# Two MLPs on one core: another place for the four units of up-weights in the orders of ScalarE, VectorE and SyncE

### What does this kernel compute?

```python
def first_block(...):
    ...
    hn = rmsnorm(x, mlp_norm_g)
    hid = jnp.square(jax.nn.relu(jnp.einsum('bsd,df->bsf', hn, w_up)))      # first MLP, M1
    x = x + jnp.einsum('bsf,fd->bsd', hid, w_down)

def second_block(x, c, ctx, c_ctx, w_mod, b_mod, ...):
    mod_x = (jax.nn.silu(c) @ w_mod[l] + b_mod[l])[:, None, :]             # the sums over "wm"
    mod_c = jax.nn.silu(c_ctx) @ w_mod[l] + b_mod[l]
    ...
    y_x = _sq_relu_mlp(_modulate(x, g_pre_mlp[l], sh2, sc2), w_mlp_in[l], w_mlp_out[l])  # second MLP, M2
    x = x + gt2 * _rmsnorm(y_x, g_post_mlp[l])

def _sq_relu_mlp(h, w1, w2):
    return jnp.square(jax.nn.relu(h @ w1)) @ w2
```

### What does the change do?

On ScalarE, VectorE and SyncE, unit 1 is handled in one piece behind p5, unit 2 behind p3's weights, unit 3 as before, and unit 0 of the next chunk behind the weights of p5 and p2, and on VectorE behind the addition of p7 too. In chunk 0 the rest of the first part of h (`part_low(b, 0, "p1")`) stands ahead of the weight sum (`second_sum`); in the other chunks the order of these two is unchanged. The tables that place the modulation sums follow: chunk 0 has 13 sums instead of 15, chunks 1 and 2 have 23 each as before, chunk 3 has 5 instead of 3. SyncE's loads of the weights and of `wm` are put in the new order. Nothing is computed otherwise than before.

```diff
--- before.py
+++ after.py
@@ -103,10 +103,10 @@
 NT_1, NT_2, NT_CTX, NT_3, NT_4 = 0, 4, 8, 10, 14
 MOD_TILES, CTX_TILES = 6 * KT, 2 * KT
 MOD_SUMS = MOD_TILES + CTX_TILES
-MOD_AFTER = (("s2", 1), ("+p2", 1), ("p6w", 1), ("p6", 1), ("s4", 1), ("u2", 2), ("p4w", 1), ("p4", 1), ("+p6", 1),
-             ("p3w", 1), ("p3", 1), ("+p4", 2), ("p1w", 2), ("p1", 1), ("s3", 1), ("+p3", 1), ("p7w", 1), ("p7", 1),
-             ("u3", 1), ("u0", 1))
-MOD_FIRST = (("top", 2), ("p1w", 3), ("u2", 4), ("p1", 1), ("s3", 1), ("p7w", 1), ("p7", 1), ("u3", 1), ("u0", 1))
+MOD_AFTER = (("s2", 1), ("+p2", 1), ("p6w", 1), ("p6", 1), ("s4", 1), ("p4w", 1), ("p4", 1), ("+p6", 1),
+             ("p3w", 1), ("u2", 2), ("p3", 1), ("+p4", 2), ("p1w", 2), ("p1", 1), ("s3", 1), ("+p3", 1), ("p7w", 1),
+             ("p7", 1), ("u3", 1), ("p5w", 1))
+MOD_FIRST = (("top", 2), ("p1w", 3), ("u2", 2), ("p1", 1), ("s3", 1), ("p7w", 1), ("p7", 1), ("u3", 1), ("p5w", 1))
 
 
 def mod_sums(i, name):
@@ -725,35 +725,35 @@
                 mods = wm_upto if b is M1 else (lambda i, name: None)
                 for i in range(NCH):
                     if i:
+                        mods(i, "s2")
                         up_half(b, i, 2)
-                        mods(i, "s2")
-                        mods(i, "p6")
-                        mods(i, "u2")
-                        up_half(b, i, 3)
-                        mods(i, "p4w")
+                        mods(i, "s4")
                         if i < FAST:
                             load_b11(b, i)
-                            mods(i, "p3w")
+                            mods(i, "+p6")
                             load_b22(b, i)
                         else:
-                            mods(i, "p3w")
+                            mods(i, "+p6")
                             plain_unit(b, 0, 2)
                             plain_unit(b, 0, 3)
+                        mods(i, "p3w")
+                        up_half(b, i, 3)
+                        mods(i, "p3")
+                        mods(i, "+p4")
                     if i < FAST:
                         if i:
-                            mods(i, "+p4")
-                        mods(i, "p1")
-                        mods(i, "p7w")
+                            mods(i, "p1w")
+                        mods(i, "+p3" if i else "s3")
                         load_b21(b, i)
-                        mods(i, "u3")
+                        mods(i, "p7")
                         up_half(b, i + 1, 0)
-                        mods(i, "u0")
-                        up_half(b, i + 1, 1)
+                        mods(i, "p5w")
                         if i + 1 < FAST:
                             load_b12(b, i + 1)
                         else:
                             plain_unit(b, 0, 0)
                             plain_unit(b, 0, 1)
+                        up_half(b, i + 1, 1)
                 for e in range(UQ):
                     plain_unit(b, 1, e)
 
@@ -1233,19 +1233,19 @@
                     if i:
                         relu_2(b, i - 1, 7)
                         part_high(b, i - 1, "p2")
-                        up_high(b, i, 1, [0])
                         part_high(b, i - 1, "p5")
-                        up_high(b, i, 1, [1])
                     relu_2(b, i, 0)
                     if i:
+                        up_high(b, i, 1)
                         down_high(b, i - 1, "p6")
                         part_high(b, i - 1, "p6")
                     relu_2(b, i, 1)
-                    up_high(b, i, 2)
                     if i:
                         down_high(b, i - 1, "p4")
                         part_high(b, i - 1, "p4")
                         down_high(b, i - 1, "p3")
+                    up_high(b, i, 2)
+                    if i:
                         part_high(b, i - 1, "p3")
                     relu_2(b, i, 2)
                     if 0 < i < FAST:
@@ -1261,9 +1261,9 @@
                         relu_2(b, i, 4)
                         up_high(b, i, 3)
                         relu_2(b, i, 5)
-                        up_high(b, i + 1, 0)
                         down_high(b, i, "p5")
                         down_high(b, i, "p2")
+                        up_high(b, i + 1, 0)
                         relu_2(b, i, 6)
                     else:
                         up_high(b, i, 3)
@@ -2496,11 +2496,10 @@
                     if i:
                         part_low(b, i - 1, "p2")
                         h_sum(b, i - 1, "s1b")
-                        up_low(b, i, 1, [0])
                         part_low(b, i - 1, "p5")
-                        up_low(b, i, 1, [1])
                         h_sum(b, i - 1, "s2")
                         mods(i, "s2")
+                        up_low(b, i, 1)
                         add_product(b, i - 1, "p2")
                         mods(i, "+p2")
                         down_low(b, i - 1, "p6")
@@ -2509,9 +2508,6 @@
                         mods(i, "p6")
                         h_sum(b, i - 1, "s4")
                         mods(i, "s4")
-                    up_low(b, i, 2)
-                    mods(i, "u2")
-                    if i:
                         down_low(b, i - 1, "p4")
                         mods(i, "p4w")
                         part_low(b, i - 1, "p4")
@@ -2520,6 +2516,9 @@
                         mods(i, "+p6")
                         down_low(b, i - 1, "p3")
                         mods(i, "p3w")
+                    up_low(b, i, 2)
+                    mods(i, "u2")
+                    if i:
                         part_low(b, i - 1, "p3")
                         mods(i, "p3")
                     if i == FAST:
@@ -2530,13 +2529,16 @@
                             did(ins, kept_merged if m else merge_step)
                     if i:
                         add_product(b, i - 1, "p4")
+                        mods(i, "+p4")
                     if i < FAST:
                         if i:
-                            mods(i, "+p4")
                             down_low(b, i, "p1")
                             mods(i, "p1w")
-                        second_sum(b, i)
+                        if i:
+                            second_sum(b, i)
                         part_low(b, i, "p1")
+                        if i == 0:
+                            second_sum(b, i)
                         mods(i, "p1")
                         h_sum(b, i, "s3")
                         mods(i, "s3")
@@ -2549,11 +2551,11 @@
                         mods(i, "p7")
                         up_low(b, i, 3)
                         mods(i, "u3")
-                        up_low(b, i + 1, 0)
-                        mods(i, "u0")
                         down_low(b, i, "p5")
+                        mods(i, "p5w")
                         add_product(b, i, "p7")
                         down_low(b, i, "p2")
+                        up_low(b, i + 1, 0)
                         h_sum(b, i, "s1a")
                         continue
                     dve.wait_ge(b.added, added_n(FAST - 1, "p4"))
```

### Where does the old version spend its time?

One profiled execution on the slowest core, in us unless ns is written; L12 is line 12 of the kernel. 1 busy time (PEld: TensorE's weight loads), 2 busy tenths in 40 slices (PEclk: granted clock), 3 DMA queues, 4 the chain that ended last, 5 costly groups with the idle time before them and its releaser, 6 DMA issues.

```text
span 1155.0 us, 15889 instructions
## 1 busy us (share of the span) xinstructions
PE 1128.8 (98%) x5973; PEld 916.6 (79%) x5973; DVE 794.1 (69%) x1154; ACT 530.8 (46%) x888; POOL 68.8 (6%) x59
## 2 busy tenths in 40 slices
PE   7999999998999999999999999999999999999997
PEld 6877776697888877788798886678988888888886
DVE  6786567778798888874778334857765637547735
ACT  7755344544543642544541112854555345445431
POOL 0000000000000100100000002500000000000000
PEclk9999999999999999999999999999999999999999
DMA  9412211237878799653425221025356465455301
GB/s 314 138 57 74 74 38 56 74 134 224 227 233 251 229 304 285 192 137 94 159 70 183 82 73 44 24 93 180 82 160 161 120 166 153 110 146 145 110 1 73
DMA packets 90765, 157.94 MB, mean 137 GB/s; under 512 B 7202, under 2 KB 40002, under 8 KB 90690
## 3 DMA queue, kind: packets, MB, share of 16 engines
q1 hardware_dynamic: 75106, 123.24, 32.2%
q0 software_dynamic: 9792, 18.88, 9.7%
q10 hardware_dynamic: 5792, 14.83, 3.9%
HBM read 153.99 MB, written 2.14 MB: 135 GB/s over the span
## 4 chain that ended last, share of the span: by engine, by line
PE 70%; DVE 16%; DMA 6%; issue 4%; ACT 3%; SPq 0%; ACTq 0%; DVEq 0%
PE gemm L1452 14%; PE gemm L1454 14%; PE gemm L1453 14%; DVE junk L2379 4%; DMA wm<-in_w_mod_turned 4%; PE gemm L1809 3%; PE gemm L1811 3%; PE gemm L1810 3%; DVE w_lo L2403 2%; DMA raw_u<-in_w_up 2%; PE gemm L1510 2%; PE aux L1700 1%; PE gemm L1740 1%; PE aux L1959 1%; PE aux L1809 1%
## 5 line engine op out<-in xcount | busy, mean ns | idle before, releaser
L1452 PE MATMUL gemm<-xt_hi,w_hi 128*128 128x512 f32 (+1 forms) x704 | 255.1, 362 | 3.5 <-DVE x L2462 3.2
L1454 PE MATMUL gemm<-xt_hi,w_lo 128*128 128x512 f32 (+1 forms) x704 | 254.2, 361 | 0.0
L1453 PE MATMUL gemm<-xt_lo,w_hi 128*128 128x512 f32 (+1 forms) x704 | 254.0, 361 | 0.0
L1452 PEld LDWEIGHTS gemm<-xt_hi,w_hi 128*128 128x128 f32 x704 | 133.1, 189 | 24.7 <-issue 4.2
L1454 PEld LDWEIGHTS gemm<-xt_hi,w_lo 128*128 128x128 f32 x704 | 133.0, 189 | 20.2
L1453 PEld LDWEIGHTS gemm<-xt_lo,w_hi 128*128 128x128 f32 x704 | 133.1, 189 | 20.0
L1206 ACT ACTIVATE h<-gemm 128x512 f32<-128x512 f32 x64 | 38.1, 595 | 168.6 <-PE gemm L1454 152.6
L2394 DVE TENSOR_TENSOR w_lo<-raw_u,w_hi 128x1024 fp32r<-128x1024 f32 x56 | 66.8, 1220 | 66.4 <-ACT w_hi L1162 66.2
L1809 PE MATMUL gemm<-w_hi,part_hi 128*128 128x512 f32 x240 | 93.5, 390 | 0.9 <-issue 0.9
L1810 PE MATMUL gemm<-w_lo,part_hi 128*128 128x512 f32 x240 | 93.4, 389 | 0.0
L1811 PE MATMUL gemm<-w_hi,part_lo 128*128 128x512 f32 x240 | 93.4, 389 | 0.0
(11 more groups left out here) (308 smaller groups left out, 2119.2 us busy)
## 6 DMA issues: line engine op xcount, KB each, us to landing
wm<-in_w_mod_turned SPq DMA_DIRECT2D x46, 512.0 KB, 4.8
w_raw<-in_w_in SPq DMA_DIRECT2D x31, 512.0 KB, 4.9
raw_u<-in_w_up SPq DMA_DIRECT2D x28, 512.0 KB, 5.2
raw_u<-in_w_mlp_in SPq DMA_DIRECT2D x28, 512.0 KB, 3.8
raw_x<-in_w_down POOLq DMA_DIRECT2D x18, 512.0 KB, 8.4
raw_x<-in_w_mlp_out POOLq DMA_DIRECT2D x18, 512.0 KB, 7.3
w_raw<-in_w_out SPq DMA_DIRECT2D x16, 512.0 KB, 3.8
raw_y<-in_w_down SPq DMA_DIRECT2D x16, 512.0 KB, 6.6
```

The lines of the kernel that those rows point to most:

```text
L1452: pe.matmul(bank, lh, rh, start=(k == 0), stop=False)
L1453: pe.matmul(bank, lh, rl, start=False, stop=False)
L1454: mm = pe.matmul(bank, ll, rh, start=False, stop=(k == KT - 1))
```

### How long did it take before?

| | before |
|---|---|
| timed, median of 3 | 1158.26 us |
| the profiled execution's own time | 1156.93 us |
| its span in the profile | 1155.0 us |
| TensorE (PE) busy | 1128.8 us, 98% |
| PE weight loads (PEld) busy | 916.6 us, 79% |
| VectorE (DVE) busy | 794.1 us, 69% |
| ScalarE (ACT) busy | 530.8 us, 46% |
| granted TensorE clock | 0.997 of full speed |

### What was predicted before the run?

The prediction took TensorE, busy for 98% of the span, as the bound, with only short waits to win: 3.3 + 2.2 + up to 0.3, about 5.8 us, so 1158.3 - 5.8 = 1152.5 us, range 1150.0 to 1156.3.

### What happened to the run time?

The kernel needs nearly the same time, 0.43% more.

| | before | after |
|---|---|---|
| timed, median of 7 runs each | 1158.35 us | 1162.98 us |
| ratio of the changed kernel to the one before | | 1.0043, 95% interval 1.0029 to 1.0057 |
| the profiled execution's own time | 1156.93 us | 1163.86 us |
| its span | 1155.0 us | 1161.9 us |
| TensorE (PE) busy | 1128.8 us | 1131.5 us |

A forecast was written before the change was run, and what follows sets the result against it.

The forecast's parts named there:

- The first piece: First MLP, chunk 0: TensorE's 3.3 us wait at p1 for the rest of h was to go.
- The pieces at the chunk ends: First MLP, where a chunk's first up-tile wants p7's bank: waits of 0.5 and 2.7 us, most to go, 2.2 us counted.
- the discount: At the chunk ends: about 1 us left for a new wait on unit 0, as TensorE arrives over 3 us earlier.
- The rival named: Unit 0 late at three chunk ends by some 3 us each: 9 us new waits against 6 won, about 1161 us; slower 0.04.
- The second MLP: The second MLP, which has no modulation sums, was to gain at most 0.3 us.

### Why was the prediction wrong?

**The main cause.** The move of units 1 and 2 costs 14.3 us, and the rest of the change gains 9.7 us. With both units back in their old places, and nothing else, the changed kernel went from 1162.98 to 1148.64 us (unit 1's loads stayed in their new place); with only their move kept, on the kernel before, it took 1172.63 us against 1158.15 us. Unit 2 has the larger share: put back alone it gave 1151.64 us, unit 1 alone 1159.28 us. Its split and its two sums, 4.7 us, used to be done while VectorE had to wait for the weights of p4; behind p3's weights they stand on the way to the rests of h that TensorE needs next. In chunk 1 VectorE idled 0.47 + 3.81 us for those weights, did the 4.7 us of work at 339 us, and the rest of h for p1 ended 3.3 us later than before. TensorE waited 1.32 and 2.43 us in chunk 1 and 2.93 and 4.25 us in chunk 2.

**What was missed, the step that failed.** The prediction summed the gains at unit 0 and in chunk 0 and gave the moves of units 1 and 2 no term at all, in its sum or in its rival; they measured 14.3 us of loss. It looked for waits in TensorE's list, and before the change there was next to none at p3 and p1 of chunks 1 and 2. What had to be asked is how much room there was: the rest of h for p1 of chunk 1 ended at 355.3 us and TensorE began with it at 358.4 us, 3.1 us later. In chunk 2 there was none, it already waited 0.31 us. VectorE was busy for 24.96 of the 25 us from 320 to 345 us, so a filler taken out of a wait there has no later gap to go into: VectorE came to that stretch 1.6 us ahead of before and left it 2.9 us behind, 4.5 of the 4.7 us. A share of 69% over the whole span hid that.

**The first piece, 3.3 us in chunk 0, was right.** The rest of h for p1 ended at 271.3 us instead of 276.6 us and TensorE began with p1 at 272.99 instead of 276.71 us, without a wait.

**The pieces at the chunk ends, 0.5 and 2.7 us, were right, and the discount on them was meant for a wait that did not come.** The prediction left 1 us for a new wait on unit 0. With units 1 and 2 in their old places no such wait is in the profile, and the two pieces are gone whole. But waits for rests of h in chunk 2 (at p4, p1 and p7) grew from 1.2 to 2.2 us, so that all waits in the first MLP went from 7.6 to 2.2 us, a gain of 5.4 us where the prediction summed 5.5. That the sum comes out with the discount of 1 us is luck.

**One term of the gain was missing: the clock.** In the kernel with both units back TensorE reached the first matmul behind the MLP at 521.64 us instead of 528.94 us, 7.3 us sooner; 5.4 us are waits, and of the other 1.9 us some 1.6 are matmuls at the full clock that had been at the lower one. Before the change the wait of 2.67 us at 472.8 us was followed by a stretch of 3.4 us in which matmuls began about 0.43 us apart instead of 0.23, at a granted clock of 0.55 from 473 to 476.5 us. The timed gain was 9.5 us. The two profiled executions lie 7.6 us apart (1156.93 and 1149.32 us), since the first was 1.2 us faster than its median and the second 0.7 us slower.

The same term made the loss larger. The changed kernel's waits in the first MLP are 10.9 us against 7.6, 3.3 us more, and yet it came out of the MLP 7.1 us later. The other 3.8 us are mostly the lower clock, whose stretches cost 6.1 us after the change and 1.6 us before; with the waits that is 7.8 us, so the account is good to about 1 us. Behind the wait of 4.25 us the granted clock was 0.50 for 6 us (columns: stretch, its length, busy time and instructions of PE, PEld, DVE, ACT and POOL, granted clock, DMA share, GB/s):

```profile
451.50:457.50 6.00, 5.95 (x14) 4.73 (x15) 5.16 (x8) 3.69 (x5) 0.00 (x0) 0.50 1.07 315
```

That is 1.2 of 2.4 GHz: the matmuls began 0.43 us apart. p1 of chunk 2 took 2.9 us longer than the 5.44 us of an undisturbed product for this reason, p1 of chunk 1 1.6 us and p4 of chunk 2 1.7 us. The Trainium skill ("TensorE: Matmul & The Clock Gate", Part 1) gives 426.7 ns from start to start for back-to-back matmuls of 512 columns at the low clock and 215.7 ns at the full one. The trace agrees with the first. At the full clock it has 0.227 us, each matmul with a weight load of its own, and that measurement counts here.

**The rival named was the wrong one.** "Unit 0 comes late at each chunk end, about 1161 us" is near the measured time, but unit 0 was never waited for in the changed kernel. The time that came out has another cause; that the number is near is chance.

**The second MLP** was left alone, as forecast. It has the same new order and no sums, TensorE waited for nothing in it, and the way from the first MLP's end to the kernel's end took 626.1 us before and 625.8 us after.

**What the theory of the gap got wrong.** It priced by the amount of work displaced. With only the two sums put back (half of the 4.7 us) the kernel took 1152.41 us, and with only the split of unit 2 put back 1156.21 us: 10.6 and 6.8 us of the 11.3 us that both give. The traces show why the halves overlap. Either one alone removes the wait at p3 of chunk 1 (1.3 us) whole, cuts the one at p1 there from 2.4 to 0.5 (sums) or 0.9 us (split) and the one at p1 of chunk 2 from 4.2 to 1.4 or 2.1 us, and with these waits goes most of the loss to the clock (6.1 us, against 0.0 and 1.6). The wait of 2.5 to 3.3 us at p4 of chunk 2 stays with either half and with both. With both back it was followed by 2.7 us lost at the lower clock, with the sums alone by none, so that in the profiled executions TensorE left the MLP 0.9 us sooner with the sums alone. The timed medians lie 0.8 us apart the other way, and their executions overlap: these two kernels can't be told apart. The sums are worth more than the split of nearly the same length. They also bring waits for their own transfers (1.81 + 3.16 us in chunk 2), and where they stand in the gap those run at the same time as the one for p4's weights. How much of the difference is that overlap, how much SyncE's other order of loads and how much where the clock happened to fall, no run separates.

### What carries over to other kernels?

Work that an engine does in its own order may be what fills a wait for a transfer, and the wait then shows in no list. Before moving such a step, look at what would end the idle time if it were gone (here the transfer for p4, landing near 328 us) and at how much room the next deliveries have (3.1 us in chunk 1, none in chunk 2). Price every step that a change moves, not only those at which a wait is to be removed. What waits for its own transfer may do best where the engine waits for another one anyway; here the sums did, though no run isolates that. And keep work between a request and its wait: "Issue the DMA early, do compute, wait on its semaphore late", in the words of the Trainium skill ("DMA: Bandwidth & Descriptors", Rules for kernel authors). The run with unit 2's work put back into the gap bears it out, 1151.64 against 1162.98 us.

### What did the runs show of the hardware?

A wait of TensorE can cost nearly as much again behind it. Waits of 2.43, 2.93 and 4.25 us were followed by 1.6, 1.7 and 2.9 us lost at a granted clock of half the full one, while the wait of 3.25 us in chunk 0 of the kernel before was followed by only 0.1 us, and that of 1.32 us also by 0.1 us. So the length of a wait alone doesn't tell the loss. The other runs say the same: with the sums put back a wait of 2.45 us cost nothing behind it, with unit 1 put back one of 3.94 us cost 1.5 us, and the clock fell only 1.2 us after TensorE had started again. No wait of up to 2.14 us in the first MLP of the eight traces was followed by a fall. Nor is the loss the same in each execution of one kernel: the seven of the changed one took 1163.9 and 1164.7 us at a mean clock of 0.992, 1163.0 and 1163.7 us at 0.994, and 1160.9 to 1162.6 us at 0.996.

The loads that add to what lies in `raw_x` (GpSimd's, 512 KB each) landed 8.2 us after their issue before the change and 9.2 us after it, medians over the stretch 262 to 500 us, where the medians of SyncE's plain loads of the same size lay between 3.9 and 7.0 us (4.8 and 5.4 us for `wm`). In chunk 2 of the changed kernel the second half of p4's weights, asked for at 405.38 us, took 13.24 us:

```profile
405.38 13.24 DMA raw_x<-in_w_down
```

In the changed kernel the chain of waits ran through this load and the one of chunk 1, which took 9.79 us from 317.95 us: they set how long the gap ahead of p4 was.
